# Moved weight loads, a split last block, a regrouped sample row and a moved bias add in an eight-core decoder step

## The chip, the cores and the metric

The kernel runs on the eight cores of one Trainium2 chip. Each core has a matrix engine (TensorE, in the rows PE, with its weight loads as PEld), a vector engine (VectorE, DVE), a scalar engine (ScalarE, ACT), a general engine (GpSimd, POOL) and an engine that issues transfers (SyncE, SP). The metric is the device time of one execution in microseconds, taken on the slowest of the eight cores. The kernel before has a median of 374.58 us in three runs, from 373.61 to 375.04.

## What is computed

One step of a one-layer mixer: 2048 prompt tokens and eight sample tokens with a long past, 1024 wide. Cut to what matters:

```python
mod = silu(c) @ w_ada + b_ada                    # shift, scale, gate
h = rmsnorm(x, norm_g) * (1 + scale) + shift
z = h @ w_in                                     # 14 parts: pu pg dq dk dv dg ch cb cc cg sq sk sv sg
a = pool_mix(pu); b = dilated_attention(dq, dk, dv); c_ = short_conv(ch, cb, cc); d = window_attention(sq, sk, sv)
y = concat([a * silu(pg), b * silu(dg), c_ * silu(cg), d * silu(sg)])      # 1152 wide
x = x + gate * (y @ w_out)
y_prompt, y_sample = rmsnorm(xp, final_g), rmsnorm(xs, final_g)
```

The new rows of dk, dv, sk, sv, of the pooling and of the convolution input are outputs too.

## The kernel before

Each core owns 256 prompt tokens and one sample token, and computes the keys and values that its tokens need from 1348 columns of h. Matrix products run as three float32r products of high and low halves (`three`, lines 708 to 710): ScalarE casts a weight tile to its high half (`raw_high`, line 1096), VectorE subtracts it to get the low half (`raw_low`, line 1365).

**Order.** After a first stage (modulation, transposes, and the values with `wv`) the projection runs over 26 tiles t of 128 output columns (`PROJ`: dk0 dq0 dk1 dq1 dk2 dq2 sk0 sq0 sq1 pu0 pg0 pu1 pg1 ...). Each tile has one to four groups of columns; group n goes to bank n % 2 and waits until group n - 2 is emptied (`project`, `emptied`). The bias of a tile's columns comes out of the product itself: one column is copied by VectorE (`shift_column`, lines 1414 and 1416), and every evacuation of that tile, on ScalarE (line 1139) or VectorE (line 1452), waits for it. sq and pg tiles are emptied by ScalarE alone, the pu tiles (two groups) by both. In VectorE's program tile t has this order: low half of the weights of tile t + 2, shift column of tile t, its evacuations, and then what is hung on single tiles. On SyncE's queue each load of a weight tile waits for the low half of the tile that had its buffer before, four tiles earlier for most.

**Values.** The values go to DRAM (`v_dram`) without their bias `vb`; after the last dk tile GpSimd issues 13 loads that bring them back in the layouts of the attention (v1, v4, v16 for the dilated one, svt for the window one, dec_vn for the sample), waits for all (`v_loaded`), and adds the bias to svt (lines 670, 672). At tile 0 one product spreads the value bias (line 802), and `sample_row` (line 745) picks the gate of the sample token out of `mod`; VectorE copies both, and the weights of tile 2 wait for it.

**Attention.** Twenty units (12 dilated, 8 window) run in ten slots of two. In slot j TensorE computes the scores of pair j, turns the probabilities of pair j - 1 and weighs the values of pair j - 2; VectorE makes the logits and gate products, ScalarE the exponentials and the copies of the turned probabilities. Into these slots the nine 128-row blocks k of the output weights are woven: `scale_slot(k)` says in which slot VectorE scales block k by the gate (`scale_out`, line 1375) and TensorE multiplies the sample token's row with it (`sample_row_parts`, line 926); ScalarE's cast comes one slot later, VectorE's low half two later. Two buffers hold the loaded blocks. GpSimd adds the bias to the own values (line 698) after pair 5 has been weighed, and stores them.

**End.** `last_slots` runs the output product in four blocks of 128 tokens by 512 columns (`out_part`), with the last slots' work between them. The sample row lies as four partial rows of 256 on partitions 0, 32, 64, 96; `sample_out` (line 990) brings them to one partition, and VectorE and ScalarE work on one row of 1024. `token_half` (line 1723) adds the residual, ScalarE squares it (line 1254) and takes the root (line 1259), `finish` (line 1718) scales the block, and SyncE stores it (line 614).

## Time and profile before

| | before |
|---|---|
| median of three runs | 374.58 us |
| the profiled execution: its own time | 373.17 us |
| its span, on core 4 | 371.4 us (cores: 362.5 to 371.4) |
| TensorE busy / VectorE / ScalarE / GpSimd on core 4 | 333.4 / 171.5 / 141.2 / 32.8 us |
| mean granted TensorE clock of core 4 | 0.970 of full speed |

The span runs from a core's first to its last instruction; the rest of the execution's time lies around it. Busy time is that of one core. A row of a timeline gives the start, the duration, engine, line and operation, written tile <- read tiles, the shapes, and in brackets how long the engine stood idle before and what released it.

### The profile page before, as it was taken

What the parts mean: (1) busy time and instruction counts of PE and PEld (TensorE: products, weight loads), DVE (VectorE), ACT (ScalarE), POOL (GpSimd) and SP (SyncE); (2) the same over time, 40 slices, a digit from 0 to 9 for tenths busy, and PEclk for the clock granted to TensorE, in tenths of its full rate; (3) what the DMA queues carried; (4) which work ended last, traced back from release to release, by engine and by line L of the source; (5) the groups of instructions that cost most, each with busy time, mean ns of one, the idle gap of its engine ahead of it and who ended that gap; (6) DMA issues with size and microseconds to landing.
All of it is one profiled execution on the core that took longest, in us unless ns stands there. A gap on an engine that the chain in (4) does not pass through costs nothing.

```text
span 371.4 us, 6060 instructions; the slowest of 8 cores (362.5 to 371.4 us)
## 1 busy us (share of the span) xinstructions
PE 333.4 (90%) x2505; PEld 278.7 (75%) x2505; DVE 171.5 (46%) x318; ACT 141.2 (38%) x249; POOL 32.8 (9%) x47
## 2 busy tenths in 40 slices
PE   0576799999999999997999997998999999879992
PEld 0236689777669799997999897967877778657682
DVE  1036737445231131401345744446347788892352
ACT  1217534334131041312334326213436777882231
POOL 0004110010010020008006000010000000200000
PEclk9996899999999999999899998998999999999999
DMA  7999971587731051007995992310301323520002
GB/s 163 287 324 354 307 275 46 165 296 252 277 101 57 2 205 58 0 2 230 302 345 178 67 227 96 115 59 2 112 3 58 116 63 111 178 94 2 2 0 113
DMA packets 18276, 52.40 MB, mean 141 GB/s; under 512 B 2719, under 2 KB 3032, under 8 KB 18120
## 3 DMA queue, kind: packets, MB, share of 16 engines
q1 hardware_dynamic: 15448, 43.35, 36.4%
q0 software_dynamic: 2800, 8.65, 9.0%
q8 instruction: 20, 0.33, 0.4%
q14 instruction: 8, 0.07, 0.1%
HBM read 47.45 MB, written 4.57 MB: 140 GB/s over the span
## 4 chain that ended last, share of the span: by engine, by line
PE 80%; DVE 5%; ACT 5%; DMA 5%; issue 3%; SPq 1%; ACTq 0%; DVEq 0%
PE psum L708 19%; PE psum L709 18%; PE psum L710 18%; PE psum L856 5%; PE psum L913 5%; PE psum L870 4%; DMA x_in<-x_rows 3%; PE psum L722 3%; PE psum L755 2%; DMA w_raw<-w_tiles 1%; PE psum L926 1%; DVE w_lo L1365 1%; DVE x_in L1323 1%; PE psum L882 1%; ACT gate_bc L1056 1%
## 5 line engine op out<-in xcount | busy, mean ns | idle before, releaser
L708 PE MATMUL psum<-h_hi_b,w_hi 128*128 128x260 f32 (+3 forms) x288 | 87.3, 303 | 4.2 <-ACT q L1137 2.3
L709 PE MATMUL psum<-h_lo_b,w_hi 128*128 128x260 f32 (+3 forms) x288 | 86.3, 300 | 0.0
L710 PE MATMUL psum<-h_hi_b,w_lo 128*128 128x260 f32 (+3 forms) x288 | 86.0, 299 | 0.0
L708 PEld LDWEIGHTS psum<-h_hi_b,w_hi 128*128 128x128 f32 x288 | 56.1, 195 | 6.3 <-ACT q L1137 2.5
L709 PEld LDWEIGHTS psum<-h_lo_b,w_hi 128*128 128x128 f32 x288 | 56.2, 195 | 0.0
L710 PEld LDWEIGHTS psum<-h_hi_b,w_lo 128*128 128x128 f32 x288 | 56.2, 195 | 0.0
L1365 DVE TENSOR_TENSOR w_lo<-w_raw,w_hi 128x1024 fp32r<-128x1024 f32 x26 | 32.2, 1242 | 42.1 <-ACT w_hi L1096 32.3
L1096 ACT CAST w_hi<-w_raw 128x1024 fp32r<-128x1024 f32 x26 | 27.1, 1047 | 28.3 <-PE psum L710 16.8
L722 PE MATMUL psum<-ada,c_silu 128*32 128x512 f32 x96 | 15.2, 752 | 10.4 <-DMA ada<-w_ada 10.4
L708 PE MATMUL psum<-wv_hi,h_hi_a 128*128 128x384 f32 x40 | 15.6, 389 | 6.5 <-DVE h_lo_a L1343 5.9
L1183 ACT ACTIVATE lg<-lg,stats 128x1024 f32<-128x1024 f32 (+1 forms) x20 | 19.1, 954 | 4.6 <-DVE stats L1533 4.6
L708 PE MATMUL psum<-wv_hi,h_hi_b 128*128 128x512 f32 (+1 forms) x48 | 20.1, 419 | 0.0
L709 PE MATMUL psum<-wv_lo,h_hi_b 128*128 128x512 f32 (+1 forms) x48 | 18.9, 395 | 0.0
L710 PE MATMUL psum<-wv_hi,h_lo_b 128*128 128x512 f32 (+1 forms) x48 | 18.9, 393 | 0.0
L870 PE MATMUL psum<-consts,lg 128*128 128x128 f32 (+1 forms) x128 | 18.3, 281 | 0.4 <-ACT p_t L1196 0.4
L1198 ACT COPY p_t<-psum 128x1024 f32<-128x1024 f32 x12 | 12.1, 1010 | 13.7 <-PE psum L870 13.7
L1533 DVE CUSTOM_DVE_ANT_0 lg<-psum,consts 128x1024 f32<-128x1024 f32 x12 | 14.2, 1223 | 5.0 <-PE psum L856 5.0
L1056 ACT ACTIVATE gate_bc<-x_in 128x1024 f32<-128x1024 f32 (+1 forms) x11 | 11.6, 1056 | 12.6 <-DMA x_in<-x_rows 12.6
L856 PE MATMUL psum<-kd,q 64*32 64x128 f32 (+4 forms) x216 | 15.2, 364 | 1.0 <-DVE stats L1533 1.0
L870 PEld LDWEIGHTS psum<-consts,lg 128*128 128x128 f32 (+1 forms) x128 | 13.4, 139 | 3.2 <-issue 2.8
L1139 ACT ACTIVATE kd<-psum,zb 128x320 f32<-128x320 f32 (+2 forms) x7 | 3.5, 503 | 31.3 <-PE psum L710 29.9
L722 PEld LDWEIGHTS psum<-ada,c_silu 128*32 128x32 f32 x96 | 2.7, 122 | 16.8 <-issue 12.6
(242 smaller groups left out, 591.3 us busy)
## 6 DMA issues: line engine op xcount, KB each, us to landing
w_raw<-w_tiles SPq DMA_DIRECT2D x26, 512.0 KB, 7.0
ada<-w_ada SPq DMA_DIRECT2D x12, 1024.0 KB, 10.2
x_in<-x_rows SPq DMA_DIRECT2D x10, 512.0 KB, 11.8
w_raw<-w_out SPq DMA_DIRECT2D x9, 512.0 KB, 3.4
consts<-const SPq DMA_DIRECT2D x1, 1947.0 KB, 12.4
v<-v_dram POOLq DMA_DIRECT2D x4, 384.0 KB, 11.3
v<-v_dram POOLq DMA_DIRECT2D x1, 1536.0 KB, 21.7
v_dram<-v_stage POOLq DMA_DIRECT2D x5, 256.0 KB, 3.5
```

What stands on the lines that cost most here:

```text
L708: pe.matmul(out, hi, mhi, start=start, stop=False)
L709: pe.matmul(out, hi, mlo, start=False, stop=False)
L710: return pe.matmul(out, lo, mhi, start=False, stop=stop)
L722: m = pe.matmul(psum[32 * c:32 * c + 32, 7 if j < 4 else 6, :], c_silu[:, 4 * r + c, :], ada[ADA_BUF[n]][:, c, :], start=(r == 0), stop=(r ...
L856: m = pe.matmul(psum[r0:r1, b, at:at + k_.shape[-1]], q_, k_, start=True, stop=True)
L870: m = pe.transpose(psum[0:w, 4 + x // 512, x % 512:x % 512 + P], lg[s % 3][:, x:x + w], ident)
L913: m = pe.matmul(o, v, pt, start=(x == 0), stop=(x == last))
L1056: nc.scalar.activation(junk_x[0:rows, :], x_in[i % 5][0:rows, :], ACT.Square, accum_out=small[0:rows, i:i + 1]).then_inc(sumsq, 1)
L1096: nc.scalar.copy(dst, raw).then_inc(raw_hi, 1)
L1183: nc.scalar.activation(lg[s % 3][:, 0:u.width], lg[s % 3][:, 0:u.width], ACT.Exp, scale=-1.0, bias=stats[:, c:c + 1], accum_out=stats[:, c ...
L1365: dve.tensor_tensor(dst, raw, hi.bitcast(F32), ALU.subtract).then_inc(raw_split, 1)
L1533: dve.tensor_tensor_reduce(out=lg[s % 3][:, 0:u.width], in0=src, in1=u.off, scale=u.slope, scalar=neg_sink[:, u.head:u.head + 1] if u.swa ...
```

## The change

- `scale_slot` goes from (1, 2, 2, 3, 4, 5, 6, 7, 8) for k = 0 to 8 to (1, 1, 2, 2, 3, 4, 5, 5, 6).
- The fourth block of the output product is done in two parts of 256 columns in two banks, with residual, square and product by `final_g` per part; the second half of the final scaling goes to ScalarE.
- The sample's gate, input, residual and result are four rows of 256, each repeated over 32 partitions; `sample_out` goes, and the sum of squares is made by a product with ones.
- The bias adds of svt (`window_values`, at the end of tile sq1) and of the own values (`own_values`, in slot 8) are made by VectorE; GpSimd keeps the stores behind them.

The diff, without the declarations of tiles and semaphores and two changed wait counts:

```diff
...
-            return 1 + k if k < 2 else k
+            return (1, 1, 2, 2, 3, 4, 5, 5, 6)[k]
...
             sp.dma_start(final_g[:], a["final_g"]).then_inc(end_loaded, 16)
-            sp.dma_start(x_s[:], a["x_rows"][SAMPLE0:SAMPLE0 + 1, :]).then_inc(end_loaded, 16)
+            for t, row in ((x_s, a["x_rows"][SAMPLE0:SAMPLE0 + 1, :]), (g_s, a["final_g"][0:1, :])):
+                sp.dma_start(t[:], row.rearrange("o (c n) -> (o c) n", c=4).unsqueeze(1).broadcast_to([4, 32, 256])).then_inc(
+                    end_loaded, 16)
             sp.wait_ge(y_ready, 1)
-            sp.dma_start(a["y_sample"], r_s[:]).then_inc(out_stored, 16)
+            sp.dma_start(a["y_sample"].rearrange("o (c n) -> (o c) n", c=4), r_s[0:P:32, :]).then_inc(out_stored, 16)
...
-            sp.wait_ge(y_ready, 3)
+            sp.wait_ge(y_ready, 4)
             sp.dma_start(a["y_prompt"][P:OWN, :], resid[:, 1, :]).then_inc(out_stored, 16)
...
-            pool.wait_ge(row_done, 2)
+            pool.wait_ge(row_done, 1)
             for name, t in (("dec_kt", dec_kv), ("dec_skt", dec_skt), ("dec_sv", dec_sv), ("pool_w", pool_w)):
...
-            pool.wait_ge(vb_ready, 1)
-            pool.wait_ge(v_loaded, 16 * 13)
-            nc.gpsimd.tensor_tensor(svt[:, 0:5, :], svt[:, 0:5, :], vb[:, 384:512].unsqueeze(1).broadcast_to([P, 5, P]),
-                                    ALU.add).then_inc(v_shifted, 1)
-            nc.gpsimd.tensor_tensor(svt[0:64, 5, :], svt[0:64, 5, :], vb[0:64, 384:512], ALU.add).then_inc(v_shifted, 1)
             def store(dst, src):
...
-            def own_values():
-                pool.wait_ge(pv_done, PDIL)
-                own = v1[:, 3:5, :]
-                nc.gpsimd.tensor_tensor(own, own, vb[:, 0:384].unsqueeze(1).broadcast_to([P, 2, 384]), ALU.add).then_inc(
-                    v_shifted, 1)
-                pool.wait_ge(v_shifted, 3)
-                pool.dma_start(a["dv_own"].rearrange("(b q) c -> q b c", q=P), own).then_inc(own_stored, 16)
-            own_values()
+            pool.wait_ge(v_shifted, 3)
+            pool.dma_start(a["dv_own"].rearrange("(b q) c -> q b c", q=P), v1[:, 3:5, :]).then_inc(own_stored, 16)
...
-            def sample_row(j):
-                pe.matmul(psum[0:1, 6 + j % 2, :], consts[:, C_SELS:C_SELS + 1], mod_chunk(j),
-                          start=True, stop=True).then_inc(row_done, 1)
+            def sample_gate():
+                for c in range(4):
+                    m = pe.matmul(psum[32 * c:32 * c + 32, 6, 0:256], consts[:, C_SELS:C_SELS + 1].broadcast_to([P, 32]),
+                                  mod[:, 256 * c:256 * c + 256], start=True, stop=True)
+                m.then_inc(row_done, 1)
...
-            def out_part(b, n, k0, k1):
-                c = slice(512 * n, 512 * n + 512)
+            def out_part(b, n, k0, k1, c0=0, c1=512):
+                c = slice(512 * n + c0, 512 * n + c1)
                 r = slice(P * b, P * b + P)
                 for k in range(k0, k1):
-                    m = three(bank(2 * b + n), y_hi[:, k, r], y_lo[:, k, r], wo_hi[k][:, c], wo_lo[k][:, c],
+                    m = three(psum[:, 0 if c0 else 2 * b + n, c0:c1], y_hi[:, k, r], y_lo[:, k, r], wo_hi[k][:, c], wo_lo[k][:, c],
                               k == 0, k == Y - 1)
...
-            def sample_out():
-                pe.wait_ge(row_parts, 1)
-                pe.wait_ge(pt_copied, NU)
-                for c in range(4):
-                    m = pe.matmul(psum[0:1, 4 + c // 2, 256 * (c % 2):256 * (c % 2) + 256], ident[:, 32 * c:32 * c + 1],
-                                  s_part[:], start=True, stop=True)
-                m.then_inc(ys_mm, 1)
+            def sample_squares():
+                pe.wait_ge(sq_done, 1)
+                pe.matmul(psum[:, 7, 256:257], consts[:, C_ONE:C_ONE + 1].broadcast_to([P, P]), small[:, 40:41],
+                          start=True, stop=True).then_inc(sample_sum, 1)
...
                 spread_sums(NPAIR - 1)
-                sample_out()
                 weigh(NPAIR - 1)
                 out_part(1, 0, 0, 7)
+                sample_squares()
                 split_done(pe, RAWS - 1)
...
                 out_part(1, 0, 8, Y)
-                out_part(1, 1, 0, Y)
+                out_part(1, 1, 0, Y, 0, 256)
+                pe.wait_ge(res_ready, 2)
+                out_part(1, 1, 0, Y, 256, 512)
...
                     spread_shift()
-                    for j in range(4, 6):
-                        sample_row(j)
+                    sample_gate()
                 if t == POOL_AT:
...
                 act.wait_ge(res_ready, n + 1)
-                nc.scalar.activation(junk_o[0:rows, half(n)], src, ACT.Square,
+                nc.scalar.activation(junk_o[0:rows, half(n + 1)], src, ACT.Square,
                                      accum_out=small[0:rows, at:at + 1]).then_inc(sq_done, 1)
+            def quarter(x):
+                return slice(512 + 256 * x, 768 + 256 * x)
+            def square_quarter(n, x, at):
+                act.wait_ge(res_ready, n + 1)
+                nc.scalar.activation(junk_o[:, quarter(x)], resid[:, 1, quarter(x)], ACT.Square,
+                                     accum_out=small[:, at:at + 1]).then_inc(sq_done, 1)
             def root(n, rows, at):
-                act.wait_ge(sq_added, n + 1)
+                act.wait_ge(sq_added, n)
                 nc.scalar.activation(small[0:rows, at:at + 1], small[0:rows, at:at + 1], ACT.Sqrt, scale=1.0 / D,
...
+            act.wait_ge(res_ready, 1)
+            nc.scalar.activation(junk_o[:, 0:256], r_s[:], ACT.Square, accum_out=small[:, 40:41]).then_inc(sq_done, 1)
+            split_high(3)
+            act.wait_ge(sample_sum, 1)
+            nc.scalar.activation(small[:, 44:45], psum[:, 7, 256:257], ACT.Sqrt, scale=1.0 / (32 * D),
+                                 bias=eps).then_inc(fstd_ready, 1)
             for n in range(2):
-                square_half(n, 1, r_s[:, half(n)], 40 + n)
-            root(0, 1, 44)
-            split_high(3)
-            for n in range(2):
-                square_half(2 + n, P, resid[:, 0, half(n)], 32 + n)
+                square_half(1 + n, P, resid[:, 0, half(n)], 32 + n)
             root(1, P, 36)
-            for n in range(2):
-                square_half(4 + n, P, resid[:, 1, half(n)], 34 + n)
-            root(2, P, 37)
+            square_half(3, P, resid[:, 1, half(0)], 34)
+            square_quarter(4, 0, 35)
+            square_quarter(5, 1, 37)
+            act.wait_ge(sq_done, 6)
+            act.wait_ge(root_bias, 1)
+            nc.scalar.activation(small[:, 39:40], small[:, 37:38], ACT.Sqrt, scale=1.0 / D, bias=small[:, 38:39]).then_inc(
+                fstd_ready, 1)
+            act.wait_ge(y_scaled, 1)
+            nc.scalar.activation(resid[:, 1, 512:1024], y_g[:, 512:1024], ACT.Identity, scale=small[:, 39:40]).then_inc(
+                y_ready, 1)
...
                                          op0=ALU.add, op1=ALU.min, accum_out=stats[:, c:c + 1]).then_inc(x_ready, 1)
+            def window_values():
+                dve.wait_ge(v_loaded, 16 * 13)
+                dve.tensor_tensor(svt[:, 0:5, :], svt[:, 0:5, :], vb[:, 384:512].unsqueeze(1).broadcast_to([P, 5, P]),
+                                  ALU.add).then_inc(v_shifted, 1)
+                dve.tensor_tensor(svt[0:64, 5, :], svt[0:64, 5, :], vb[0:64, 384:512], ALU.add).then_inc(v_shifted, 1)
+            def own_values():
+                dve.wait_ge(pv_done, PDIL)
+                own = v1[:, 3:5, :]
+                dve.tensor_tensor(own, own, vb[:, 0:384].unsqueeze(1).broadcast_to([P, 2, 384]), ALU.add).then_inc(
+                    v_shifted, 1)
...
                     split_low(0)
+                    own_values()
                 if j == PDIL + 3:
...
                     dve.tensor_copy(vb_small[:], psum[:, 5, 0:3])
+                    dve.wait_ge(row_done, 1)
                     dve.tensor_copy(vb[:], bank(4)).then_inc(vb_ready, 1)
-                    for j in range(4, 6):
-                        dve.wait_ge(row_done, j - 3)
-                        for b in range(2):
-                            dve.wait_ge(v_stored[b], v_stores(11 + (11 + b) % 2))
-                        dve.tensor_copy(gate_s[:, half(j)], psum[0:1, 6 + j % 2, :]).then_inc(row_copied, 1)
+                    for b in range(2):
+                        dve.wait_ge(v_stored[b], v_stores(11 + (11 + b) % 2))
+                    dve.tensor_copy(gate_s[:], psum[:, 6, 0:256]).then_inc(row_copied, 1)
                 if t == 0:
                     raw_low(4 + 2)
+                if t == last_tile("sq"):
+                    window_values()
                 if t == last_tile("sk"):
...
-            def sample_half(n):
-                c = half(n)
-                link(dve.tensor_tensor(r_s[:, c], psum[0:1, 4 + n, :], gate_s[:, c], ALU.mult))
-                dve.tensor_tensor(r_s[:, c], r_s[:, c], x_s[:, c], ALU.add).then_inc(res_ready, 1)
+            def sample_residual():
+                link(dve.tensor_tensor(r_s[:], psum[:, 7, 0:256], gate_s[:], ALU.mult))
+                dve.tensor_tensor(r_s[:], r_s[:], x_s[:], ALU.add).then_inc(res_ready, 1)
             def add_squares(n, rows, at, to):
-                dve.wait_ge(sq_done, 2 * n + 2)
+                dve.wait_ge(sq_done, 2 * n + 1)
                 dve.tensor_tensor(small[0:rows, to:to + 1], small[0:rows, at:at + 1], small[0:rows, at + 1:at + 2],
...
-            def finish(n, rows, std, dst, src):
+            def finish(n, rows, std, dst, src, g):
                 dve.wait_ge(fstd_ready, n + 1)
                 link(dve.reciprocal(small[0:rows, std:std + 1], small[0:rows, std:std + 1]))
-                dve.scalar_tensor_tensor(dst, src, small[0:rows, std:std + 1], final_g[0:rows, :], ALU.mult, ALU.mult).then_inc(
+                dve.scalar_tensor_tensor(dst, src, small[0:rows, std:std + 1], g, ALU.mult, ALU.mult).then_inc(
                     y_ready, 1)
+            def quarter(x):
+                return slice(512 + 256 * x, 768 + 256 * x)
+            def token_quarter(x):
+                dve.wait_ge(out_mm, 4 + x)
+                dve.tensor_tensor(resid[:, 1, quarter(x)], psum[:, 0 if x else 3, 256 * x:256 * x + 256], x_own[:, 1, quarter(x)],
+                                  ALU.add).then_inc(res_ready, 1)
...
             dve.wait_ge(row_mm, Y)
-            dve.tensor_copy(s_part[:], psum[:, 7, 0:256]).then_inc(row_parts, 1)
+            dve.wait_ge(end_loaded, 16 * 4)
+            dve.wait_ge(own_stored, 16)
+            sample_residual()
             weigh_gate(NPAIR - 1)
-            dve.wait_ge(end_loaded, 16 * 3)
-            dve.wait_ge(own_stored, 16)
-            dve.wait_ge(ys_mm, 1)
-            for n in range(2):
-                sample_half(n)
             gate_o(NPAIR - 1)
             gated(NPAIR)
-            add_squares(0, 1, 40, 44)
             split_low(3)
-            finish(0, 1, 44, r_s[:], r_s[:])
+            finish(0, P, 44, r_s[:], r_s[:], g_s[:])
             for n in range(2):
...
             token_half(1, 0)
-            finish(1, P, 36, resid[:, 0, :], resid[:, 0, :])
-            token_half(1, 1)
-            add_squares(2, P, 34, 37)
-            finish(2, P, 37, resid[:, 1, :], resid[:, 1, :])
+            finish(1, P, 36, resid[:, 0, :], resid[:, 0, :], final_g[:])
+            dve.tensor_tensor(y_g[:, half(0)], resid[:, 1, half(0)], final_g[:, half(0)], ALU.mult)
+            token_quarter(0)
+            dve.wait_ge(res_ready, 5)
+            dve.tensor_tensor(y_g[:, quarter(0)], resid[:, 1, quarter(0)], final_g[:, quarter(0)], ALU.mult)
+            dve.wait_ge(sq_done, 5)
+            link(dve.tensor_tensor(small[:, 38:39], small[:, 34:35], small[:, 35:36], ALU.add))
+            dve.tensor_scalar(small[:, 38:39], small[:, 38:39], 1.0 / D, EPS, ALU.mult, ALU.add).then_inc(root_bias, 1)
+            token_quarter(1)
+            dve.wait_ge(res_ready, 6)
+            link(dve.tensor_tensor(y_g[:, quarter(1)], resid[:, 1, quarter(1)], final_g[:, quarter(1)], ALU.mult))
+            dve.wait_ge(fstd_ready, 3)
+            link(dve.reciprocal(small[:, 39:40], small[:, 39:40]))
+            dve.sem_inc(y_scaled, 1)
+            dve.tensor_scalar(resid[:, 1, half(0)], y_g[:, half(0)], small[:, 39:40], None, ALU.mult).then_inc(y_ready, 1)
```

## Rows read from the trace of the kernel before

**Rows 1.** Spans of the cores: us from first to last instruction, mean granted clock
```profile
core 4: 371.4 us, clock 0.970
...
core 6: 369.3 us, clock 0.978
```

**Rows 2.** Busy time by stretch, core 4: stretch, length, engines (instructions), PEclk, DMA share, GB/s
```profile
190.00:192.50 2.50, 2.50 (x23) 2.50 (x22) 0.31 (x2) 0.53 (x2) 0.00 (x0) 1.00 1.02 383
```

**Rows 3.** Timeline of GpSimd, core 4, where it adds the window values' bias
```profile
197.71 1.57 POOL L670 TENSOR_TENSOR svt<-svt,vb 128x640 f32<-128x640 f32 x1 [22.45 <-DMA dec_vn<-v_dram]
```

**Rows 4.** Timeline of VectorE, core 4, tiles 8 and 9 of the projection
```profile
187.05 0.15 DVE L1414 TENSOR_TENSOR zb<-psum,consts 128x1 f32<-128x1 f32 x1
189.02 1.23 DVE L1365 TENSOR_TENSOR w_lo<-w_raw,w_hi 128x1024 fp32r<-128x1024 f32 x1 [1.81 <-ACT w_hi L1096]
190.16 0.15 DVE L1416 COPY zb<-psum 128x1 f32<-128x1 f32 x1
192.76 0.49 DVE L1452 TENSOR_SCALAR z_u<-psum,zb 128x264 f32<-128x264 f32 x1 [2.45 <-PE psum L710]
```

**Rows 5.** Timeline of ScalarE, core 4, the first bank of tile 9
```profile
190.41 0.48 ACT L1139 ACTIVATE z_u<-psum,zb 128x264 f32<-128x264 f32 x1 [1.42 <-DVE zb L1416]
190.78 0.15 ACT L1135 COPY z_u<-psum 128x3 f32<-128x3 f32 x1
```

**Rows 6.** Timeline of VectorE, core 4, a copy of 256 columns at the end
```profile
342.21 0.42 DVE L1727 COPY s_part<-psum 128x256 f32<-128x256 f32 x1
```

**Rows 7.** Timeline of SyncE's queue, core 4, a load of a weight tile
```profile
195.15 0.33 SPq L571 DMA_DIRECT2D w_raw<-w_tiles  x1
```

**Rows 8.** Timeline of TensorE, core 4, the gap before tile 6
```profile
175.47 0.66 PE L708 MATMUL psum<-h_hi_b,w_hi 128*128 128x354 f32 x1 [2.25 <-ACT q L1137]
```

**Rows 9.** Busy time by stretch, core 4, right after that gap
```profile
175.00:178.00 3.00, 2.53 (x9) 2.53 (x9) 1.24 (x2) 1.47 (x3) 0.26 (x1) 0.54 0.93 327
```

**Rows 10.** Timelines of VectorE and GpSimd, core 6, tile 9 and the bias
```profile
192.12 0.49 DVE L1452 TENSOR_SCALAR z_u<-psum,zb 128x264 f32<-128x264 f32 x1 [2.48 <-PE psum L710]
...
200.92 1.57 POOL L670 TENSOR_TENSOR svt<-svt,vb 128x640 f32<-128x640 f32 x1 [24.70 <-DMA dec_vn<-v_dram]
```

**Rows 11.** Timeline, core 4, slots 6 to 10 and the output product's start
```profile
315.05 0.46 DVE L1578 SCALAR_TENSOR_TENSOR y_t<-gates,vb_small,y_t 128x128 f32<-128x128 f32 x1
...
320.87 1.69 DVE L1578 SCALAR_TENSOR_TENSOR y_t<-gates,vb_small,y_t 128x128 f32<-128x128 f32 x1
...
325.13 1.24 PE L913 MATMUL psum<-p_t,svt 128*64 128x128 f32 x16 [1.40 <-ACT p_t L1196]
...
330.47 1.24 PE L913 MATMUL psum<-p_t,svt 128*64 128x128 f32 x16 [0.96 <-DVE gate_r L1564]
...
334.20 0.47 PE L708 MATMUL psum<-wo_hi,y_hi 128*128 128x512 f32 x1 [0.46 <-DVE y_lo L1623]
...
338.92 0.40 PE L710 MATMUL psum<-wo_hi,y_lo 128*128 128x512 f32 x1
```

**Rows 12.** DMA issues: transfer, queue, operation, count, KB each, median us to landing
```profile
w_raw<-w_out SPq DMA_DIRECT2D x9, 512.0 KB, 3.4
```

**Rows 13.** Timeline of TensorE, core 4: row products at tile 0, in a slot
```profile
128.55 1.88 PE L745 MATMUL psum<-mod,consts 128*1 128x512 f32 x4
...
294.23 0.64 PE L926 MATMUL psum<-w_raw,y_t 128*32 128x256 f32 x8
```

**Rows 14.** Timeline of TensorE, core 4, the gathering of the sample row
```profile
346.26 1.89 PE L990 MATMUL psum<-s_part,consts 128*1 128x256 f32 x8
```

**Rows 15.** Timeline, core 4, from the last residual to the last store's issue
```profile
364.86 0.69 DVE L1723 TENSOR_TENSOR resid<-psum,x_own 128x512 f32<-128x512 f32 x1 [3.33 <-PE psum L710]
...
365.58 0.63 ACT L1254 ACTIVATE junk_o<-resid 128x512 f32<-128x512 f32 x1 [4.69 <-DVE resid L1723]
...
367.05 1.28 DVE L1718 SCALAR_TENSOR_TENSOR resid<-resid,small,final_g 128x1024 f32<-128x1024 f32 x1
...
368.37 0.35 SPq L614 DMA_DIRECT2D y_prompt<-resid  x1
```

More of the change, by code:

```diff
@@ L222, in build_program @@
         lt.at = rest_at + 32768
-        gate_s = lt.put("gate_s", [1, D])
+        gate_s = lt.put("gate_s", [P, 256])
         y_t = lt.put("y_t", [P, Y, QW])
@@ L289, in build_program @@
         ep = Plan(ha_at)
-        x_s = ep.put("x_s", [1, D])
-        r_s = ep.put("r_s", [1, D])
+        x_s = ep.put("x_s", [P, 256])
+        g_s = ep.put("g_s", [P, 256])
+        r_s = ep.put("r_s", [P, 256])
         junk_o = ep.put("junk_o", [P, D])
-        s_part = ep.put("s_part", [P, 256])
         assert ep.at <= v16_at
@@ L299, in build_program @@
         resid = Plan(svt_at).put("resid", [P, 2, D])
+        y_g = Plan(lg2_at).put("y_g", [P, D])
         psum = ctx.enter_context(nc.psum_tensor("psum", [P, 8, 512], F32))
@@ L368, in build_program @@
         row_mm = sem("row_mm")
-        row_parts = sem("row_parts")
-        ys_mm = sem("ys_mm")
+        sample_sum = sem("sample_sum")
         out_mm = sem("out_mm")
@@ L374, in build_program @@
         sq_added = sem("sq_added")
+        root_bias = sem("root_bias")
+        y_scaled = sem("y_scaled")
         fstd_ready = sem("fstd_ready")
@@ L1082, in raw_high @@
                     elif t == 2:
-                        act.wait_ge(row_done, 2)
+                        act.wait_ge(row_done, 1)
                     else:
@@ L1357, in raw_low @@
                     elif t == 2:
-                        dve.wait_ge(row_done, 2)
+                        dve.wait_ge(row_done, 1)
                     else:
```

1 line of the change is left out of this document (added).

## Prediction

> **What bounds the kernel now.** I read the spans of the cores first, then the busy time by stage, then what each engine waits for around the edits. Core 4 is the slowest and core 6 is 2.1 us behind it [rows 1]. The profiled execution took 373.17 us, of which 371.4 are core 4's span; the other 1.8 us lie around it and stay. That execution is 1.4 us under the median of the three timed runs, 374.58. I make the sum on the span and add the difference to the median.
>
> In the projection stage TensorE is busy without a gap: 2.50 of 2.50 us at full clock, while the DMA engines are busy too (share 1.02, 383 GB/s) [rows 2]. Whatever stops TensorE there is added to the time. GpSimd, on the other hand, sits 22.45 us until the last value row (dec_vn) has landed at 197.7, and only then adds the value bias to svt [rows 3]. Nothing waits for that: TensorE's first product with svt is at 325.13 [rows 11].
>
> **The bias of the window values, moved to VectorE.** This term decides. The new window_values stands in VectorE's program at the end of tile 8 (sq1) and waits for all 13 value loads. VectorE gets there at 187.2, right after the shift column of tile 8 [rows 4]; the loads are there at 197.7 [rows 3]. VectorE runs its instructions in order, so behind the wait stand the low half of tile 11's weights, the shift column of tile 9, and the emptying of tile 9's second bank. ScalarE cannot empty tile 9's first bank (group 30) without that shift column: its evacuation starts 0.25 us after it [rows 4, 5]. TensorE needs that bank for tile 10 (group 32). It can still do groups 30 and 31, whose banks and weights are ready, and runs dry where group 31 ends, at 192.76, where VectorE now empties it [rows 4].
>
> After the landing TensorE still waits for the two adds, 0.73 + 0.20 (128x640 lies between 0.42 for 256 columns [rows 6] and 1.23 for 1024 [rows 4], by interpolation 0.82, less 0.09 of overlap; the second is a fifth as wide); for the low half, 1.14 [rows 4]; for ScalarE's start, 0.25; for its evacuation and short copy, 0.52 [rows 5]; and 0.15 for the hop. That is 3.0. With the landing unchanged, core 4 loses 197.71 + 3.0 - 192.76 = 8.0 us.
>
> The landing will not be quite unchanged. Each load of a later weight tile waits for the low half of the tile four before it. In the trace one is issued when the low half begun at 189.02 ends, about 190.2, and one at 195.15 [rows 4, 7]; both now come after the landing. Each is 512 KB, 1.4 us at 383 GB/s [rows 2] and 2.8 at half of it. For core 4 I take 2.5 us off (from 0 to 3.4), which leaves 5.5.
>
> By the Trainium skill ("DMA: Bandwidth & Descriptors", Issuing engines are not separate DMA queues) transfers issued by SyncE and GpSimd run on the same 16 engines and interleave. By that rule the relief is what these bytes took; without it there would be none, and core 4's term would be 8.0.
>
> **The clock after such a gap.** TensorE's gap of 2.25 us before 175.47 [rows 8] is followed by a stretch at a granted clock of 0.54, about the lower level of 1.2 GHz [rows 9]. 0.46 of these 3 us are lost: 1.4. The new gap is longer, so I add 1.4 (from 0 to 3). Core 4's term: 5.5 + 1.4 = 6.9.
>
> **Core 6 is hit harder.** There the values land at 200.92, while group 31 ends at 192.12 [rows 10]. Its VectorE would be blocked over the issue of two weight loads and part of a third; I take 3.3 off (0 to 4.2). 200.92 - 3.3 + 3.0 - 192.12 + 1.4 = 9.9 us.
>
> **Output weights two slots ahead.** Per 128-row block of the weights VectorE has a scaling and a low half (1.2 each) and ScalarE a cast. Their order moves, not their number. In the late, short slots TensorE waits 1.40 at 325.13, 0.96 at 330.47 and 0.46 at 334.20 [rows 11]: VectorE is late there. It is late first because its product at 320.87 took 1.69 us instead of 0.46 at 315.05 [rows 11], while GpSimd added the own values; that goes with the move of own_values to VectorE, which puts an instruction of 0.95 (by the same interpolation) into slot 8. Slots 7 to 10 lose three of six weight steps on VectorE; slots 1, 3 and 5 get one more each. Slot 1 has room, and the sample row's product for block 1 hides there, about 0.5. Slot 3 now has the load that slot 4 had, which fits. Slot 5 runs 1.1 over, so TensorE waits some 0.6 in slot 6; ScalarE's two casts in slot 6 give some 0.5 in slot 7; about 0.5 is left in slot 9 behind own_values. Sum: 2.8 + 0.5 - 1.6 = 1.7 us gained (from -1.0, more waits come than go, to 3.4, none comes). On SyncE's queue each load waits for the scaling and the row product of the block two before it; with a median of 3.4 us to landing [rows 12] each comes within its slot, and costs up to 0.5 where it doesn't. The loads for the end on SyncE's queue and the store of the own values on GpSimd's come well before anyone waits for them.
>
> **The sample row in four groups.** At tile 0 two 512-column products of one output row take 1.88 us; four of 256 columns on four groups of partitions take 0.64, as the same shape does in the slots [rows 13]. The weight split of tile 2 on ScalarE and VectorE waits for these, and the next load for it; all of it moves up together: 1.2 us gained (0 to 1.3). At the end the eight instructions that gather the row, 1.89 us on TensorE, go [rows 14]. They covered its wait for the last gate product (a wait of that kind is up to 0.96 [rows 11]); I count 0.5 as uncovered: 1.4 gained (0.9 to 1.9). The sum of squares comes back as two one-column instructions, 0.2 (0.1 to 0.5). Copies and squares of this row lie in VectorE's and ScalarE's idle time before the last output blocks.
>
> **The last block in small steps.** 54 matmuls of 256 columns replace 27 of 512. 23 matmuls of some 264 columns show in 2.50 us, of which about two began before [rows 2]: 0.11 to 0.12 each. 20 steps of 512 columns take 4.72 [rows 11]: 0.236, with the first one's start. 54 x 0.118 = 6.4 against 27 x 0.23 = 6.25: 0.15 lost (0 to 0.4). From the last residual to the store's issue the trace has 3.51 us, 364.86 to 368.37 [rows 15]. Of this the residual falls from 0.69 to 0.42 [rows 6], the square from 0.63 to about 0.4, the addition (0.2 with its hop) is done beforehand, and the product of 1.28 becomes two halves on two engines, 0.65 as for 512 columns. That saves 1.3 (0.6 to 1.6).
>
> **The sum.** Gains: 1.7 + 1.2 + 1.4 - 0.2 - 0.15 + 1.3 = 5.2 us on every core. Core 4: 371.4 + 6.9 - 5.2 = 373.1. Core 6: 369.3 + 9.9 - 5.2 = 374.0, now the slowest. The span rises by 2.6 us, the profiled execution to 375.8, the median to 377.2. What is late next is TensorE's own work, in every stage but the gap at tile 10.
>
> **Rivals.**
> First, faster: TensorE does not run dry, because the values land in time. Then only the gains remain: 371.4 - 5.2 = 366.2, a time of 369.4. For it: DMA traffic thins once the weight loads stop. Against it: up to 189 the transfers are the same as now. The sign turns where the landing comes before 193.6 on core 4 and before 195.0 on core 6, 4.1 and 5.9 us earlier than in the trace. The Trainium skill ("GPSIMD Engine Reference", 4.1 Engine selection) puts elementwise work on VectorE and calls GpSimd about twice as slow for two inputs. The durations here agree (1.57 on GpSimd [rows 3], 0.82 by interpolation on VectorE), and by that rule alone the move can only help. Chance 0.17.
> Second, about no change: the relief is larger, around 6 us on core 6 and 4 on core 4, or the clock is not lost: 374.5. Chance 0.15.
> Third, the weights do not come ahead: VectorE or ScalarE becomes the bound of slots 5 to 7 and the 1.7 us is gone: 378.9; with an unchanged landing besides, over 380. For it: slots 3 to 5 would hold what only slot 4 holds now. Chance 0.10.
> The forecast, 375 to 380, has 0.58.
>
> **How the numbers follow.** A change under about 0.5%, 1.9 us, can't be told from none here. The first rival gives 0.15 of faster and 0.02 of no change; the second 0.13 of no change and 0.02 of faster; the forecast 0.08 of no change and 0.50 of slower; the third 0.10 of slower. Faster 0.17, same 0.23, slower 0.60. The range leaves out most of the first rival and the end of the third: 372.8 to 380.6.
>
> **What would show it.** Right: VectorE idle for 7 to 10 us before the first add on svt, released by the landing of dec_vn; TensorE idle for 5 to 9 us before group 32, released by ScalarE's evacuation of z_u; a granted clock near one half after it; the slots and the end about 4 us shorter. Wrong: no gap of TensorE between tiles 9 and 10, or one that is made up before the first scores; waits of over 1 us at the row products of the slots; more than 3 us from the last residual to the store's issue.

## The result: slower by 2.1 per cent, and the profile after

The changed kernel takes 381.41 us (median of four, 379.90 to 383.06) where the kernel before takes 374.10 beside it: a ratio of 1.0214, 95% interval 1.0175 to 1.0253. The forecast was 377.2, the range ended at 380.6. The sign was right, and so was the chain of waits that brings it; the rise is 7.3 us and was forecast as 2.6. The profiled execution took 382.03. In some executions two or four of the cores run for long stretches at a granted clock of 0.81 and the time is 2 to 4 per cent longer; the comparisons leave these out, and where a trace below has such cores, the others are used.

Spans of the cores after, as in [rows 1]:

```profile
core 4: 379.0 us, clock 0.959
core 6: 380.2 us, clock 0.952
```

The timeline of core 4: start, length, engine, line, operation, and in brackets the idle time ahead of it and what ended it. It answers to [rows 3 to 5, 8, 11, 13, 15].

```profile
128.06 0.64 PE L735 MATMUL psum<-mod,consts 128*32 128x256 f32 x8
...
173.98 0.43 PE L697 MATMUL psum<-h_hi_b,w_hi 128*128 128x354 f32 x1 [1.60 <-ACT q L1126]
...
196.47 0.82 DVE L1546 TENSOR_TENSOR svt<-svt,vb 128x640 f32<-128x640 f32 x1 [12.17 <-DMA dec_vn<-v_dram]
197.21 0.28 DVE L1548 TENSOR_TENSOR svt<-svt,vb 64x128 f32<-64x128 f32 x1
197.41 1.21 DVE L1371 TENSOR_TENSOR w_lo<-w_raw,w_hi 128x1024 fp32r<-128x1024 f32 x1
198.55 0.14 DVE L1422 COPY zb<-psum 128x1 f32<-128x1 f32 x1
...
198.79 0.48 ACT L1128 ACTIVATE z_u<-psum,zb 128x264 f32<-128x264 f32 x1 [12.74 <-DVE zb L1422]
...
199.46 0.56 PE L697 MATMUL psum<-h_hi_b,w_hi 128*128 128x260 f32 x1 [9.65 <-ACT z_u L1124]
...
332.35 0.63 PE L861 MATMUL psum<-consts,lg 128*128 128x128 f32 x4 [0.61 <-ACT p_t L1185]
...
340.30 1.24 PE L904 MATMUL psum<-p_t,svt 128*64 128x128 f32 x16 [1.26 <-DVE gate_r L1584]
...
355.93 1.24 PE L904 MATMUL psum<-p_t,svt 128*64 128x128 f32 x16 [0.48 <-DVE gate_r L1584]
...
373.05 0.42 DVE L1747 TENSOR_TENSOR resid<-psum,x_own 128x256 f32<-128x256 f32 x1 [1.56 <-PE psum L699]
...
375.45 0.34 SPq L618 DMA_DIRECT2D y_prompt<-resid  x1
```

VectorE sits 12.17 us until the last value row has landed; then the two adds, the low half, the shift column and ScalarE's evacuation follow in the predicted order, and TensorE starts 2.99 us after the landing (3.0 were predicted). It has waited 9.65 us. The chain of waits of this core, from 165 to 201 us (start, length, what), says the same in one line:

```profile
173.92 22.53 DMA dec_vn<-v_dram
```

Core 6, the slowest now, against [rows 10]:

```profile
197.31 0.82 DVE L1546 TENSOR_TENSOR svt<-svt,vb 128x640 f32<-128x640 f32 x1 [10.05 <-DMA dec_vn<-v_dram]
...
200.31 0.56 PE L697 MATMUL psum<-h_hi_b,w_hi 128*128 128x260 f32 x1 [8.44 <-ACT z_u L1124]
```

Busy time by stretch on core 4 (stretch, length, PE, PEld, DVE, ACT, POOL, granted clock, DMA share, GB/s), as in [rows 9]:

```profile
200.00:203.00 3.00, 3.00 (x16) 3.00 (x15) 1.23 (x1) 0.27 (x1) 1.45 (x3) 0.50 0.45 64
203.00:206.00 3.00, 3.00 (x24) 3.00 (x23) 0.16 (x1) 1.28 (x1) 0.00 (x0) 0.90 0.85 94
212.00:216.00 4.00, 4.00 (x32) 4.00 (x31) 3.60 (x12) 1.47 (x3) 0.00 (x0) 0.81 0.92 116
```

TensorE restarts at the lower of its two levels (0.50, 1.2 GHz) and is back at 2.4 GHz soon after 203. Then comes what the prediction did not have: from about 210 to 226 a granted clock of 0.81, neither level. All eight cores have such a stretch in this execution, of 5.5 to 15 us.

By stages, in the mean of the eight cores: from the spread shift to the end of the sample row's product 2.92 us before and 1.68 after; from there to the first scores 131.5 and 144.4; from the first scores to the first output product 69.44 and 68.01 (median core); from there to the last product 30.21 and 29.41; from there to the end of the span 7.0 and 6.1. So the projection lost 12.9 us a core and the rest gained some 4.4.

### The profile page after: what moved, and what is told of

It is laid out like the page before. It is cut to its first block, busy times and chain, and to the rows that moved or that the text cites. A ratio compares the mean times of both kernels' runs of the same rounds, so it can differ in the third digit from the quotient of the medians.

```text
span 380.2 us, 6112 instructions; the slowest of 8 cores (369.6 to 380.2 us)
## 1 busy us (share of the span) xinstructions
PE 332.7 (88%) x2530; PEld 282.1 (74%) x2530; DVE 168.6 (44%) x321; ACT 141.0 (37%) x250; POOL 28.0 (7%) x44
## 4 chain that ended last, share of the span: by engine, by line
PE 69%; DMA 11%; DVE 6%; ACT 6%; issue 4%; POOL 2%; SPq 1%; ACTq 0%; POOLq 0%; DVEq 0%
PE psum L697 17%; PE psum L698 16%; PE psum L699 16%; DMA dec_vn<-v_dram 6%; PE psum L847 4%; PE psum L904 4%; DMA x_in<-x_rows 3%; PE psum L861 3%; PE psum L711 3%; PE psum L746 2%; DMA w_raw<-w_tiles 2%; DVE w_lo L1371 1%; POOL v L653 1%; DVE x_in L1329 1%; ACT gate_bc L1045 1%
## 5 line engine op out<-in xcount | busy, mean ns | idle before, releaser
L697 PE MATMUL psum<-h_hi_b,w_hi 128*128 128x260 f32 (+3 forms) x288 | 88.4, 307 | 12.3 <-ACT z_u L1124 8.4
L698 PE MATMUL psum<-h_lo_b,w_hi 128*128 128x260 f32 (+3 forms) x288 | 87.3, 303 | 0.0
L699 PE MATMUL psum<-h_hi_b,w_lo 128*128 128x260 f32 (+3 forms) x288 | 87.1, 302 | 0.0
L697 PEld LDWEIGHTS psum<-h_hi_b,w_hi 128*128 128x128 f32 x288 | 57.6, 200 | 14.4 <-DVE w_lo L1371 8.6
L698 PEld LDWEIGHTS psum<-h_lo_b,w_hi 128*128 128x128 f32 x288 | 57.6, 200 | 0.0
L699 PEld LDWEIGHTS psum<-h_hi_b,w_lo 128*128 128x128 f32 x288 | 57.5, 200 | 0.0
L697 PE MATMUL psum<-h_hi_a,w_hi 128*128 128x320 f32 x48 | 15.6, 325 | 1.8 <-ACT kd L1128 1.8
L697 PE MATMUL psum<-wo_hi,y_hi 128*128 128x512 f32 (+1 forms) x45 | 16.0, 356 | 0.0
L699 PE MATMUL psum<-wo_hi,y_lo 128*128 128x512 f32 (+1 forms) x45 | 15.7, 349 | 0.0
## 6 DMA issues: line engine op xcount, KB each, us to landing
ada<-w_ada SPq DMA_DIRECT2D x12, 1024.0 KB, 11.1
```

What stands on the lines that cost most here:

```text
L697: pe.matmul(out, hi, mhi, start=start, stop=False)
L698: pe.matmul(out, hi, mlo, start=False, stop=False)
L699: return pe.matmul(out, lo, mhi, start=False, stop=stop)
```

## The experiments

The theory, A: VectorE's wait for the values is the whole loss, and the other edits keep their gain. The rivals: part of the loss comes from the other edits (B); the clock, and not the waiting, is what was underestimated (C, with variants). The stages are those above, read from each core's timeline; a gap is TensorE's idle time before tile 10 (for e5_bias_at_tile9 the one that VectorE's wait makes a tile later). What is lost at half clock is half of the time from the end of the gap until the granted clock leaves 0.50; on core 4 above these are the 0.54 us up to 200, the 3.00 after it and some 0.6 behind 203, and the loss is 2.1. Times are medians, with the number of runs.

| kernel | mean gap, us | lost at half clock after it, mean us | row end to first scores, mean | first scores to output, median | time, us |
|---|---|---|---|---|---|
| before | none | none | 131.5 | 69.44 | 374.1 (4) |
| changed | 8.7 | 2.3 | 144.4 | 68.01 | 381.4 (4) |
| e1_gpsimd_bias | none | none | 131.2 | 68.01 | 367.0 (2) |
| e2_bias_alone | 8.3 | 2.4 | 143.0 | 69.45 | 383.1 (3) |
| e3_bias_at_tile14 | none | none | 131.1 | 68.01 | 367.9 (3) |
| e4_filled_gap | 1.2 | 0 | 139.9 | 68.01 | 375.4 (4) |
| e5_bias_at_tile9 | 4.9 | 2.0 | 137.7 | 68.01 | 372.8 (1) |
| e6_half_filled | 4.7 | 1.9 | 141.4 | 68.00 | 377.7 (3) |
| e9_changed_again, cores 2, 3, 6, 7 | 8.2 | 2.4 | 142.1 | 68.1 | 378.7 (1) |

The kernel before took 374.28 beside the first four (one run), 372.41 beside e5_bias_at_tile9 to e8_own_on_gpsimd (five), 372.84 beside e9_changed_again and e10_own_in_slot10 (five) and 372.46 beside the last two (one). The theories are told apart by the stages; of the times expected below all but that of e12_block3_later_b were missed, by 0.3 to 3.0 us and in both directions.

**The moved bias, alone and taken out.** In e1_gpsimd_bias:

```diff
...
-                if t == last_tile("sq"):
-                    window_values()
...
+            pool.wait_ge(v_loaded, 16 * 13)
+            nc.gpsimd.tensor_tensor(svt[:, 0:5, :], svt[:, 0:5, :], vb[:, 384:512].unsqueeze(1).broadcast_to([P, 5, P]),
+                                    ALU.add).then_inc(v_shifted, 1)
...
```

> The changed kernel with the two window adds and their wait back on GpSimd; all else of the change is kept. Theory A (VectorE's wait at tile 8 is the whole loss, and the other edits bring the 4.4 us that the stages of the traces show): TensorE has no gap before group 32, row end to first scores is back at 130 to 135 us, and the time is 374.1 - 4.4 = 369.7, ratio to the kernel before 0.988. Rival B (part of the loss comes from the other edits, for instance from the earlier weight loads or from the clock): the projection stage stays 2 us or more above the kernel before and the time is 372 to 377.

In e2_bias_alone, the kernel before with the opposite edit:

```diff
-            pool.wait_ge(v_loaded, 16 * 13)
...
+                if t == last_tile("sq"):
+                    window_values()
```

> The kernel before with only the two window adds and their wait moved to VectorE at the end of tile 8. Theory A: the gaps of 8 to 10 us before group 32 are there, row end to first scores is 10 to 17 us longer on the cores, and the time is 374.1 + 7.3 + 4.4 = 385.8, ratio 1.031. Rival B: 379 to 382, as the gap alone costs only its 8 us less what later stages give back.

The gap is there with the bias alone (core 7 of e2_bias_alone) and gone without it:

```profile
197.46 0.83 DVE L1534 TENSOR_TENSOR svt<-svt,vb 128x640 f32<-128x640 f32 x1 [12.37 <-DMA dec_vn<-v_dram]
...
200.46 0.56 PE L702 MATMUL psum<-h_hi_b,w_hi 128*128 128x260 f32 x1 [9.86 <-ACT z_u L1129]
```

Theory A holds, B falls: the other edits cost the projection nothing (131.2 against 131.5). e2_bias_alone loses 11.5 us there. Its time, 383.1, lies between A's 385.8 and B's 382: it rises by only 9, because a slowest core is compared with a slowest core (in the mean of the eight cores the spans rise by 11.1). For the same reason e1_gpsimd_bias is 2.7 us faster than expected: over the eight cores its spans are 362.7 and 361.8 in the mean of the two executions (368.13 and 365.96 us), those of the profiled execution before 366.9, which is the 4 to 5 us of the stages.

**The place, not the engine.** In e3_bias_at_tile14 the adds stay on VectorE:

```diff
-                if t == last_tile("sq"):
+                if t == 14:
```

> The changed kernel with the two window adds still on VectorE, but at the end of tile 14 instead of tile 8, about 10 us after the values have landed. Theory A (the place of the wait costs, not the engine): VectorE doesn't wait there, no gap of over 1 us in tiles 9 to 16, and the time is 369.5 to 370.5, ratio 0.988 to 0.990. Rival E (the adds and later stores cost VectorE or the weights: VectorE has no 0.9 us free in the projection): 371.5 to 374.

```profile
214.60 0.82 DVE L1546 TENSOR_TENSOR svt<-svt,vb 128x640 f32<-128x640 f32 x1
```

No idle time ahead of it, no gap, and the same projection as with the adds on GpSimd. The Trainium skill ("GPSIMD Engine Reference", 4.1 Engine selection) prefers VectorE for elementwise work, about twice as fast with two inputs. The duration agrees (0.82 here; 1.57 on GpSimd [rows 3]), but e1_gpsimd_bias and e3_bias_at_tile14 show that it is worth nothing here: what counts is what stands behind the wait.

**The clock.** e4_filled_gap and, with 30 products, e6_half_filled, give TensorE work in the gap:

```diff
+                if t == 10:
+                    split_done(pe, 4 + t)
+                    for i in range(60):
+                        pe.matmul(bank(3, 264), w_hi[t % 3][:, i % KD, :], h_hi_b[:, i % KD, 0:264], start=True, stop=True)
                 project(t)
```

> The changed kernel with 60 extra products of 264 columns (0.12 us each, 7.3 us) on TensorE before tile 10, into a bank that nobody reads then, so that TensorE works while VectorE waits. The wait itself stays. Theory C (idleness takes the clock: half clock for some 4 us and 0.81 for up to 14 us after): the granted clock stays near 1 until 226, the projection stage is 3 to 5 us shorter than in the changed kernel, and the time is 376.5 to 378.5. Rival D (the 0.81 stretch isn't tied to the gap, only the half clock is): 379.5 and the 0.81 stays. Rival F (the extra products stand in the way on cores with a short gap, and the clock costs little): 381 to 382.

> The changed kernel with 30 extra products in the gap instead of 60 (3.65 us of work, then some 5 us idle). TensorE starts tile 10 when it did before, so only the clock can change the time. Theory G (the price of the clock grows with the idle time): half of the 4.5 us comes back, row end to first scores 142 in the mean, time 378.5 to 380. Rival T (5 us of idleness cost as much as 9): 144 in the mean, 381.

e4_filled_gap, core 4: the extra products, TensorE's start of tile 10, and the stretches after it.

```profile
187.62 7.49 PE L1027 MATMUL psum<-h_hi_b,w_hi 128*128 128x264 f32 x60
...
196.28 0.36 PE L697 MATMUL psum<-h_hi_b,w_hi 128*128 128x260 f32 x1 [1.17 <-ACT z_u L1128]
```

```profile
196.00:200.00 4.00, 3.72 (x31) 3.75 (x32) 1.49 (x3) 1.41 (x4) 2.25 (x4) 1.00 1.36 255
200.00:204.00 4.00, 4.00 (x35) 4.00 (x34) 1.42 (x3) 2.42 (x4) 0.00 (x0) 1.00 0.84 50
208.00:212.00 4.00, 4.00 (x35) 4.00 (x34) 3.81 (x13) 1.47 (x3) 0.00 (x0) 1.00 0.83 208
```

VectorE waits as before, TensorE does 7.5 us of work that nobody uses, and the kernel is 6 us faster than the changed one (3.4 faster than its repeat, e9_changed_again). The clock stays at full through these stretches, on every core. What is left over the 131.2 of e1_gpsimd_bias is 8.7: the products and 1.2 of gap, and nearly nothing else. So the first half of C holds: on top of a gap that is waited out idle comes a price for the clock. Whether the 0.81 belongs to it or not (rival D), this run doesn't tell. The price is what the stage takes over 131.2, less the gap: 144.4 - 131.2 - 8.7 = 4.5 for the changed kernel. For e6_half_filled, with 3.7 us of products, it is 141.4 - 131.2 - 4.7 - 3.7 = 1.8, which looks like theory G, a price that falls with the idle time.

e5_bias_at_tile9 shortens the gap instead:

```diff
-                if t == last_tile("sq"):
+                if t == 9:
```

> The changed kernel with the two window adds one tile later, at the end of tile 9. TensorE then has two more groups of about 2.9 us that it can do before it runs dry, so the gap falls from a mean of 8.7 to some 2.9 us. Theory G (the clock's price grows with the gap): some 1.4 us on top, row end to first scores 131.2 + 2.9 + 1.4 = 135.5 in the mean of the cores, time 370 to 372. Rival T (any gap over some 2 us costs the full 4.5 us): 138.6 in the mean, time 373.5 to 375.5.

The price is 137.7 - 131.2 - 4.9 = 1.6. The gap was 4.9 and not 2.9 (3.0 to 6.4 by core), which is 2.0 of the 2.2 by which G's 135.5 missed; T's 4.5 is refuted. One core had a gap of 2.98 and kept the full clock, while [rows 8, 9] show half clock after 2.25: a short gap may cost nothing or 1.4.

4.5 is out of line with 1.8 and 1.6. The changed kernel was run again beside the others:

> The changed kernel itself, again, beside the others. Its first trace has a stretch at a granted clock of 0.81 some 20 us after the gap on all 8 cores; none of e2_bias_alone, e5_bias_at_tile9 and e6_half_filled has one after gaps of 3 to 10 us, at half clock for some 4 us alone. Theory J (the 0.81 belonged to that execution and not to the gap): no 0.81 here, row end to first scores 142 to 143 in the mean instead of 144.4, time 379 to 380.5. Rival K (this kernel's gap brings it each time): 0.81 on most cores again, 144.4, time 381 to 382.

Core 2 of e9_changed_again, and below it core 2 of the changed kernel's first trace, whose gap begins at 186.8:

```profile
192.00:196.00 4.00, 1.38 (x6) 1.41 (x7) 2.89 (x6) 1.48 (x3) 2.74 (x5) 0.50 0.38 96
196.00:200.00 4.00, 4.00 (x28) 4.00 (x27) 0.84 (x2) 0.45 (x1) 0.60 (x2) 0.74 1.11 267
200.00:204.00 4.00, 4.00 (x35) 4.00 (x34) 1.54 (x3) 2.30 (x4) 0.00 (x0) 1.00 0.62 62
208.00:212.00 4.00, 4.00 (x35) 4.00 (x34) 3.68 (x13) 1.55 (x4) 0.00 (x0) 1.00 1.13 137
```

```profile
182.00:186.00 4.00, 4.00 (x32) 4.00 (x31) 0.00 (x0) 0.57 (x1) 0.00 (x0) 0.81 1.00 335
```

Theory J holds: after a gap of 8.51 us core 2 of e9_changed_again has the half clock and no 0.81; e2_bias_alone has none either, on any core, after gaps of 6.9 to 9.9; and in the first trace cores 2 and 3 have the 0.81 already before their gaps, from 137 for 4 us and from 182 on, there with TensorE busy throughout. The 0.81 belongs to an execution and not to this gap. In the first trace it took 2.7 us a core in this stage, 2.1 of them after the gap (one less the granted clock, summed over those stretches). The four timed executions of the changed kernel have mean clocks of 0.956 to 0.959 over the cores, its repeat at 378.7 has 0.964, and e2_bias_alone has 0.964 to 0.967; so the other three, of which no trace is kept, probably had such stretches too. Whether a gap makes them likelier stays open.

Without the 0.81 the changed kernel's price by the stage is 4.5 - 2.7 = 1.8; for e9_changed_again's cores it is 142.1 - 131.2 - 8.2 = 2.7, for e2_bias_alone 143.0 - 131.5 - 8.3 = 3.2. Kernels without a gap differ by 1.1 in this stage (131.1 to 132.2), so each of these prices is uncertain by about that much. The half clock itself, in the table, is the closer measure: 1.9 to 2.4 in the mean, for mean gaps of 4.7 to 8.7, and 1.4 to 3.0 by core, in no order of length (2.9 after 3.92 in e6_half_filled, 1.7 after 8.51 in e9_changed_again). With that theory G loses its support: what fell from 4.5 was the 0.81, and no growth of the price with the gap is shown from 3.5 us on.

**The slots and the own values.** e7_old_slots and e8_own_on_gpsimd start from e1_gpsimd_bias and undo one edit each:

```diff
-            return (1, 1, 2, 2, 3, 4, 5, 5, 6)[k]             # e7_old_slots
+            return 1 + k if k < 2 else k
```

> The kernel with the window adds back on GpSimd (e1_gpsimd_bias) and besides with the output weights scaled in the slots of the kernel before; own_values stays on VectorE. First scores to the first output product took 69.44 us before and 68.01 with both. Theory A (the earlier weights bring the gain): 69.4 to 70.0, since own_values' 0.95 us is added to slots that are as full as they were. Rival H (moving own_values off GpSimd brings half of it): 68.7. Time 367 + 0.7 to 2.

> The kernel with the window adds back on GpSimd (e1_gpsimd_bias) and besides with own_values back on GpSimd; the weights stay two slots ahead. Theory A: VectorE's product beside GpSimd's add takes 1.7 us again instead of 0.46, in place of 0.95 for the add itself, so first scores to first output product is 68.3 instead of 68.01. Rival H: 68.7 to 69.2. Rival I (VectorE has 0.95 us less to do in slot 8 and nothing is late): 67.2, with the wait of 1.26 us gone. Time 366 to 368.

From the first scores to the first output product: 68.01 with both edits, 69.1 on four cores and 69.8 to 70.1 on the other four with the old slots (370.5 us, seven runs from 367.9 to 371.5, ratio to before 0.995, interval 0.990 to 0.999), 68.37 with own_values on GpSimd (369.8, one run). Theory A holds both times: 1.1 or more of the 1.43 come from the weights, 0.35 from own_values. Core 0 of e8_own_on_gpsimd shows what the 0.35 is:

```profile
312.42 1.69 DVE L1598 SCALAR_TENSOR_TENSOR y_t<-gates,vb_small,y_t 128x128 f32<-128x128 f32 x1
...
312.05 1.80 POOL L701 TENSOR_TENSOR v<-v,vb 128x768 f32<-128x768 f32 x1 [76.39 <-PE psum L918]
```

VectorE's product, 0.46 by itself, ends just after GpSimd's add. The 0.95 us that replace this on VectorE are not free: they make the gate product late that ends the 1.26 at 340.30. e10_own_in_slot10 moves them to where VectorE is idle:

```diff
+                if j == NPAIR:
+                    own_values()
                 gate_o(j - 2)
...
                     split_low(0)
-                    own_values()
```

> The kernel with the window adds back on GpSimd (e1_gpsimd_bias) and besides with own_values on VectorE in slot 10 after the inverse sums, where VectorE is idle for 5.6 us, instead of in slot 8. Theory A (the 0.95 us of this add are what makes the gate product late that ends TensorE's wait of 1.26): that wait falls to 0.3 to 0.4, first scores to first output product takes 67.1 instead of 68.01, and the store of the own values still lands before the sample row's residual; time 366. Rival L (the 1.26 is set by the low halves of y and the weights ahead of it): 68.0. Rival M (the store now lands too late and VectorE waits for it before the last gate): 68 to 69 or a longer end.

```profile
320.43 1.24 PE L910 MATMUL psum<-p_t,svt 128*64 128x128 f32 x16 [0.39 <-DVE gate_r L1583]
```

The stage takes 67.13, as expected. But the time was 369.0 (two runs), no better than e1_gpsimd_bias: in the profiled execution of both, the core that ended last had met something else. Core 6 of e1_gpsimd_bias:

```profile
287.77 0.64 PE L923 MATMUL psum<-w_raw,y_t 128*32 128x256 f32 x8 [1.84 <-DMA w_raw<-w_out]
```

The execution it comes from took 372.3 us and is not one of the two in the table; the half clock followed this wait, and the stage took 71.62 there. The changed kernel has such a wait on core 3 (1.02), e10_own_in_slot10 on core 1 (1.72) and two others; the kernel before on none of eight. It is a weight block that lands late, perhaps because two are now fetched within a slot. The last two kernels spread them:

```diff
-            return (1, 1, 2, 2, 3, 4, 5, 5, 6)[k]
+            return (1, 1, 2, 3, 4, 4, 5, 5, 6)[k]             # e11_block3_later
+            return (1, 1, 2, 3, 3, 4, 5, 5, 6)[k]             # e12_block3_later_b
```

> The kernel of e10_own_in_slot10 with the output weights scaled in slots 1, 1, 2, 3, 4, 4, 5, 5, 6 instead of 1, 1, 2, 2, 3, 4, 5, 5, 6. In the kernels with the latter one or two of the eight cores wait 1.0 to 1.8 us in slot 2 for the load of a weight block; none does in the kernel before. Theory P (that load comes late because two blocks are asked for in one slot and used in the next): no such wait in slot 2 on any core; slot 6 has one step more on VectorE, so some 0 to 0.6 us comes there; first scores to first output product 67.1 to 67.7 on all cores, and the time is 366 to 368. Rival Q (the load is late whatever the slot): a wait for w_out of over 1 us on some core again, in slots 2 to 5, or slots 4 and 5, which now use two blocks each, have it.

> The same with slots 1, 1, 2, 3, 3, 4, 5, 5, 6. Theory P: no wait in slot 2 either; slot 5 has four steps of 1.2 us on VectorE instead of three, so TensorE waits about 1 us more in slot 6, and first scores to first output product takes 67.9 to 68.4; time 367 to 369. Rival Q as in e11_block3_later.

No core waits for w_out in either. Over all traces that supports theory P: with the slots 1, 1, 2, 2 and so on 11 of 72 cores have such a wait, of 0.4 to 1.8 us, and with any other slots none of 40. Two traces alone would not show it, since e4_filled_gap and e6_half_filled have none either. But VectorE's steps come back as waits in slots 6 to 8, in e12_block3_later_b on core 0:

```profile
304.37 2.19 PE L910 MATMUL psum<-p_t,v 128*64 128x128 f32 x44 [1.41 <-DVE gate_r L1583]
```

The stage takes 68.26 in e11_block3_later (67.1 to 67.7 were expected, so the price on VectorE was put too low) and 68.41 in e12_block3_later_b (67.9 to 68.4), alike on the cores at full clock; the times are 368.4 (four runs) and 367.8 (five, 366.8 to 369.3), with 372.5 before. Both, like e1_gpsimd_bias and e3_bias_at_tile14, beat the kernel before by 1 to 2 per cent, and the changed one: their 14 times end at 369.3, and the lowest of the kernel before is 370.9. These runs do not tell the four from each other.

## Why the prediction was wrong in size

The steps that failed are sizes and one missing term. On core 6, the slowest core of the forecast and of the measurement, the gap came out at 8.44 us where 8.5 was forecast, but the clock took 5.6 after it (2.7 at one half, 2.9 at 0.81) where 1.4 stood: 4.2 of the 6.2 us that the forecast of its span lacks. On core 4 the start of the gap was wrong.

**What bounds, and the mechanism of the wait: right.** The instructions behind the wait were named rightly, and so were the group at which TensorE stops, the releaser, and the 3.0 us after the landing. The sign rested on the timeline alone.

**The relief of the landing: smaller than forecast.** 2.5 us were taken on core 4 and 3.3 on core 6. Counted from GpSimd's first value load, the adds begin 30.7 us later before and 30.3 after on core 4: 0.4. On core 6 it is 33.0 and 29.7: 3.3. That core 6 fits and core 4 doesn't is in part chance, as this delay is 28.4 to 33.0 on core 4 over the seven kernels with these adds on GpSimd. In the mean of the eight cores it is 30.4 before and 29.0 after, a relief of 1.4; by the forecast's own formula without relief the gaps would have been 10.1, and they were 8.7. Over all kernels the mean is 29.6 to 31.3 with the adds on GpSimd and 28.3 to 29.0 with VectorE's wait at tile 8. The Trainium skill ("DMA: Bandwidth & Descriptors", Issuing engines are not separate DMA queues) says that transfers interleave, whichever engine issued them, and the traces agree that something is given back. That the loads put off are what gives it back was not tested by itself.

**The start of core 4's gap: wrong.** The forecast kept group 31's end. Core 4's wait before tile 6 fell from 2.25 [rows 8] to 1.60, and the full clock held after it, so TensorE ran dry some 3 us sooner (at 189.8 instead of 192.8) while the values came only 1.2 sooner. 5.5 became 9.65. Time gained ahead of a wait on a transfer is lost in the wait. By core the spans rose by 5.0 to 12.0 us, and core 4's by 7.6.

**The clock: mis-sized.** 1.4 (0 to 3) was taken from the short gap. The half clock alone is 1.9 to 2.4 in the mean for gaps of 5 to 9 us, within the stated 0 to 3. The 0.81 of the first trace, 2.9 on core 6, was in no term. As it belongs to an execution and not to the change, this part of the miss is bad luck: the repeat, by its mean clock without such stretches, took 378.7 us beside 372.8 before, a rise of 5.9 (one run). That is still more than twice the 2.6 that were forecast.

**Core 6's sum.** 374.0 was forecast, 380.2 came. The half clock took 2.7 instead of 1.4 (1.3 more), the 0.81 2.9, longer waits for weight tiles and the half clock behind them, ahead of the gap, 2.7, the rest of the projection 0.4; the gains fell short by 0.6; against that the core reached tile 0 1.7 earlier. Together 6.2 us. Of these the half clock and the gains are terms that the prediction had.

**The gains: 5.2 forecast, 4.2 to 4.6 measured.** The sample row at tile 0 gave 1.24 against 1.2, and its new product takes the 0.64 of [rows 13]. The slots gave 1.43 against 1.7; the 0.6 in slot 6 came as said (0.61), but the wait behind own_values was 1.26 and not 0.5. A late weight block was bounded by 0.5; it cost 0.4 to 1.8 on one to three cores in seven of the nine traces with these slots. The output part gave 0.8 against 1.05, with the uncovered half microsecond at the gate (0.48). At the end 3.51 became 2.40, 1.1 against 1.3 (by the stage from the last product to the end of the span 0.7 to 1.1).

**The rivals.** The first, values in time, did not come. The second, about no change, did not either: the relief was smaller than forecast, not larger. The third, weights that do not come ahead, falls by e7_old_slots.

## What to carry to other kernels

Before work moves to a faster engine, look at what it waits for and at what stands behind it there: GpSimd's wait of 22 us cost nothing, and VectorE's wait of 10 to 12 us for the same transfer cost 12.9 us of a stage in which VectorE feeds TensorE. Work out such a wait on every core, not on the slowest alone, and don't count time gained ahead of it. To find what a gap costs beyond its length, fill it with work that nobody needs.

## What the runs showed of the hardware

Idle time of 3.5 to 10 us cost TensorE 1.4 to 3.0 us more after it, at a granted clock of one half; the same wait filled with products cost nothing more. Shorter idle times went either way: the half clock after 1.84 (e1_gpsimd_bias, core 6) and 2.25, full clock after 1.60 and 2.98. A granted clock of 0.81 appears in some executions, on some cores, before a gap as well as after one. The Trainium skill ("TensorE: Matmul & The Clock Gate", Part 1: The HAM clock gate) tells of a limiter that takes a whole die to 13/16 of full speed. The level agrees with the 0.81 here; the whole die does not, as in e9_changed_again cores 0, 1, 4 and 5 had mean clocks of 0.89 to 0.90 and the other four 0.955 to 0.97.
